# Expert outputs spread to tokens in two fp32r parts with an ungated 0/1 choice, the gate applied in VectorE's addition

**Profile.** The page is one execution under the profiler, slowest core; times in us unless marked ns, Lnnn a source line. Parts: engine busy times, 40 slices in busy tenths (PEclk is TensorE's granted clock), DMA queues, the critical chain, the costliest instruction groups (busy, mean ns, idle before and its releaser), DMA issues.

```text
span 1664.9 us, 21152 instructions
## 1 busy us (share of the span) xinstructions
PE 1581.3 (95%) x7128; PEld 1256.5 (75%) x7128; DVE 1259.1 (76%) x1544; ACT 1060.5 (64%) x1258; POOL 18.7 (1%) x47
## 2 busy tenths in 40 slices
PE   5997999999899779999999999999999999999995
PEld 4776788887777657787787787787777777777783
DVE  5665654544566579889988988998998988988994
ACT  3553444444346347777777777777777777776773
POOL 0010000000001000000000000000000000000000
PEclk9997999999899779999999999999999999999998
DMA  9431555555333139999999998998998998998990
GB/s 324 137 126 64 187 180 179 189 188 177 110 130 103 63 121 331 369 327 332 361 332 331 361 351 310 360 365 298 359 364 299 366 356 299 364 363 304 352 356 27
DMA packets 197578, 437.68 MB, mean 263 GB/s; under 512 B 10132, under 2 KB 26516, under 8 KB 197396
## 3 DMA queue, kind: packets, MB, share of 16 engines
q1 hardware_dynamic: 196516, 433.31, 74.0%
q0 software_dynamic: 1008, 3.67, 0.6%
HBM read 435.91 MB, written 1.05 MB: 262 GB/s over the span
## 4 chain that ended last, share of the span: by engine, by line
PE 85%; DVE 7%; issue 4%; ACT 3%; DMA 1%; DVEq 0%; ACTq 0%; SPq 0%
PE bank L1060 26%; PE bank L1062 25%; PE bank L1061 25%; DVE w_lo L328 2%; PE bank L1293 2%; PE bank L1222 2%; ACT w_hi L323 2%; DVE x_res L992 1%; DVE hid L769 1%; PE bank L1303 1%; PE bank L1157 1%; PE bank L1144 1%; PE bank L1143 1%; DMA const<-in_const 1%; PE bank L1046 1%
## 5 line engine op out<-in xcount | busy, mean ns | idle before, releaser
L328 DVE TENSOR_TENSOR w_lo<-raw,w_hi 128x1024 fp32r<-128x1024 f32 x820 | 989.9, 1223 | 247.5 <-ACT w_hi L323 238.8
L323 ACT CAST w_hi<-raw 128x1024 fp32r<-128x1024 f32 x820 | 854.4, 1050 | 407.4 <-PE bank L1062 403.4
L1060 PE MATMUL bank<-w_hi,hT_hi 128*128 128x512 f32 x1376 | 565.8, 411 | 8.8 <-DVE hT_lo L693 2.6
L1062 PE MATMUL bank<-w_hi,hT_lo 128*128 128x512 f32 x1376 | 547.5, 398 | 0.0
L1061 PE MATMUL bank<-w_lo,hT_hi 128*128 128x512 f32 x1376 | 546.8, 397 | 0.0
L1060 PEld LDWEIGHTS bank<-w_hi,hT_hi 128*128 128x128 f32 x1376 | 261.1, 190 | 87.4 <-issue 15.2
L1062 PEld LDWEIGHTS bank<-w_hi,hT_lo 128*128 128x128 f32 x1376 | 260.7, 189 | 63.5
L1061 PEld LDWEIGHTS bank<-w_lo,hT_hi 128*128 128x128 f32 x1376 | 261.4, 190 | 58.2 <-issue 1.9
L1060 PE MATMUL bank<-w_hi,hidT_hi 128*128 128x512 f32 x560 | 222.9, 398 | 4.2 <-DVE hidT_lo L897 4.2
L1062 PE MATMUL bank<-w_hi,hidT_lo 128*128 128x512 f32 x560 | 221.9, 396 | 0.0
L1061 PE MATMUL bank<-w_lo,hidT_hi 128*128 128x512 f32 x560 | 221.5, 396 | 0.0
(11 more groups left out here) (172 smaller groups left out, 760.1 us busy)
## 6 DMA issues: line engine op xcount, KB each, us to landing
raw<-in_l_we SPq DMA_DIRECT2D x336, 1024.0 KB, 5.1
raw<-in_l_w SPq DMA_DIRECT2D x42, 1024.0 KB, 5.1
raw<-in_l_w_in SPq DMA_DIRECT2D x32, 512.0 KB, 6.9
raw<-in_l_w_in SPq DMA_DIRECT2D x8, 1024.0 KB, 5.5
raw<-in_l_w_out SPq DMA_DIRECT2D x8, 1024.0 KB, 5.0
const<-in_const SPq DMA_DIRECT2D x1, 1168.5 KB, 8.9
x_res<-in_x SPq DMA_DIRECT2D x1, 1024.0 KB, 4.9
gain<-in_l_norm_mix POOLq DMA_DIRECT2D x2, 512.0 KB, 6.7
```

The costliest lines, as they stand in the source:

```text
L323: act.copy(w_hi[:, m % CUT_SLOTS, :], raw_half(m)).then_inc(hi_done, 1)
L328: dve.tensor_tensor(w_lo[:, m % CUT_SLOTS, :], raw_half(m), w_hi[:, m % CUT_SLOTS, :].bitcast(F32), ALU.subtract).then_inc(cut_done, 1)
L1060: pe.matmul(out, a_hi, hi, start=first, stop=False)
L1062: return pe.matmul(out, a_lo, hi, start=False, stop=last)
```

**Starting point.**

- median of 3 executions: 1666.53 us
- lowest, highest: 1660.32, 1666.9 us
- profiled execution, its span: 1664.9 us
- TensorE (PE) busy: 1581.3 us, 95%
- VectorE (DVE) busy: 1259.1 us, 76%
- ScalarE (ACT) busy: 1060.5 us, 64%
- chain that ended last: PE 85%, DVE 7%, issue 4%, ACT 3%, DMA 1%
- DMA over the span: 437.68 MB, 262 GB/s read

**Task.**

```python
def moe_swiglu(h, w_router, we1, we3, we2):
    logits = (x @ w_router).astype(jnp.float32)
    top_val, top_idx = lax.top_k(logits, TOP_K)      # 2 of 8
    gates = jax.nn.softmax(top_val, axis=-1)
    ...
    def body(y, inp):
        tok, g, e = inp
        xb = x_pad[tok]
        hid = jax.nn.silu(xb @ we1[e]) * (xb @ we3[e])
        return y.at[tok].add((hid @ we2[e]) * g[:, None].astype(xb.dtype)), None
```

**Modification.**

`y` is now kept in two fp32r parts: ScalarE's copy rounds to `y_hi`, and VectorE subtracts that from the bank to get `y_lo`. `spread` is the transposed 0/1 choice without the gate, stored as fp32r. Each of the four scatter outputs is the sum of two fp32r matmuls, `spread` by `y_hi` and `spread` by `y_lo`. The gate is applied where VectorE adds a bank to the residual, in one multiply-add with a scalar for each partition. As the scatter in a trip is that of the expert before, the gates lie in an array with a zero column ahead. The two gating products of a trip become one copy of the choice, and `y_lo` needs two more memsets.

```diff
@@ buffers
-        gated = work[:, o:o + TT * CAP].rearrange("p (t c) -> p t c", t=TT)
+        chosen = work[:, o:o + TT * CAP].rearrange("p (t c) -> p t c", t=TT)
         o += TT * CAP
-        spread = work[:, o:o + S]
+        expert_rows = work[0:2 * NE, o:o + S]
         o += S
-        y_sb = work[:, o:o + D]
+        spread = in_work("spread", o, [P, S])
+        o += S
+        y_hi = in_work("y_hi", o, [P, D])
+        o += D
+        y_lo = in_work("y_lo", o, [P, D])
...
-        gate = small[:, 256:272].rearrange("p (t e) -> p t e", t=TT)
+        gate_after = small[:, 320:320 + TT * (NE + 1)].rearrange("p (t e) -> p t e", t=TT)
+        gate = gate_after[:, :, 1:NE + 1]
@@ ScalarE, end of a trip
-                    act.copy(y_sb[:, half * 512:(half + 1) * 512], bank[6 + half][:, :]).then_inc(y_copied, 1)
+                    act.copy(y_hi[:, half * 512:(half + 1) * 512], bank[6 + half][:, :]).then_inc(y_hi_done, 1)
@@ VectorE, gates_and_counts
+                link(dve.memset(gate_after[:, :, 0:1], 0.0))
@@ VectorE, ahead of the trips
-                dve.memset(spread, 0.0).then_inc(spread_ready, 1)
+                dve.memset(spread[:, :].bitcast(F32), 0.0).then_inc(spread_ready, 1)
                 for half in range(2):
-                    dve.memset(y_sb[:, half * 512:(half + 1) * 512], 0.0).then_inc(y_copied, 1)
+                    cols = slice(half * 512, (half + 1) * 512)
+                    dve.memset(y_hi[:, cols].bitcast(F32), 0.0).then_inc(y_hi_done, 1)
+                    dve.memset(y_lo[:, cols].bitcast(F32), 0.0).then_inc(y_done, 1)
@@ VectorE, in a trip
-                def add_scattered(i):
+                def add_scattered(i, before_gate):
...
-                        dve.tensor_tensor(xs, xs, bank[SCATTER_BANKS[item]][:, :], ALU.add).then_inc(scatter_added, 1)
+                        dve.scalar_tensor_tensor(out=xs, in0=bank[SCATTER_BANKS[item]][:, :], scalar=before_gate[t],
+                                                 in1=xs, op0=ALU.mult, op1=ALU.add).then_inc(scatter_added, 1)
+
+                def y_rest(i):
+
+                    for half in range(2):
+                        cols = slice(half * 512, (half + 1) * 512)
+                        dve.wait_ge(y_hi_done, 2 * i + 3 + half)
+                        dve.tensor_tensor(y_lo[:, cols], bank[6 + half][:, :], y_hi[:, cols].bitcast(F32), ALU.subtract
+                                          ).then_inc(y_done, 1)
...
                         if m == 2 * (SCATTER + 1) + CUT_SLOTS:
-                            add_scattered(i)
+                            add_scattered(i, [gate_after[:, t, bass.ds(e, 1)] for t in range(TT)])
                         if m == 2 * SPREAD - CUT_SLOTS:
 
-                            for t in range(TT):
-                                dve.tensor_scalar(
-                                    gated[:, t, :], pick[:, bass.ds(e, 1), t, :].rearrange("p e c -> p (e c)"),
-                                    gate[:, t, bass.ds(e, 1)], None, ALU.mult).then_inc(gated_ready, 1)
+                            dve.tensor_copy(chosen.rearrange("p t c -> p (t c)"),
+                                            pick[:, bass.ds(e, 1), :, :].rearrange("p e t c -> p (e t c)")
+                                            ).then_inc(chosen_ready, 1)
...
+                        if m == 2 * PER_FFN + CUT_SLOTS - 1:
+                            y_rest(i)
                         if not (last and m >= 2 * PER_FFN):
                             cut_lo(dve, 2 * FFN0[1] + m, trip)
@@ TensorE
             def scatter(i):
 
                 pe.wait_ge(spread_ready, i + 1)
-                pe.wait_ge(y_copied, 2 * i + 2)
+                pe.wait_ge(y_done, 2 * i + 2)
                 for item in range(4):
                     t, half = item // 2, item % 2
-                    pe.matmul(bank[SCATTER_BANKS[item]][:, :], spread[:, t * P:(t + 1) * P],
-                              y_sb[:, half * 512:(half + 1) * 512], start=True, stop=True).then_inc(scatter_done, 1)
+                    for part in (y_hi, y_lo):
+                        ins = pe.matmul(bank[SCATTER_BANKS[item]][:, :], spread[:, t * P:(t + 1) * P],
+                                        part[:, half * 512:(half + 1) * 512], start=(part is y_hi), stop=(part is y_lo))
+                    ins.then_inc(scatter_done, 1)
...
-                    pe.wait_ge(gated_ready, per_trip(trip, 2) + 2)
+                    pe.wait_ge(chosen_ready, trip + 1)
```

More of the change, by code:

```diff
@@ L147, in hybrid_trunk, with in_work @@
         gain = sb("gain", [P, D])
+        work_at = -(-nc.sbuf_base // 32) * 32
         work = sb("work", [P, TT * 3 * D + 2 * KD * S])
+        def in_work(name, column, shape):
+            return nc.alloc_sbuf_tensor_at(name, shape, F32R, offset=work_at + 4 * column)
         hid = sb("hid", [P, TT, GROUP])
@@ L158, in hybrid_trunk @@
         wr_cut = sb("w_router_cut", [P, KD, 2, NE], F32R)
-        small = sb("small", [P, 320])
+        small = sb("small", [P, 340])
         idx8 = sb("idx8", [P, TT, 8], U32)
@@ L200, in hybrid_trunk @@
         rstd_x = small[:, 314:316]
-        expert_rows = y_sb[0:2 * NE, 0:S]
         square = hid[:, :, :].rearrange("p t n -> p (t n)")
@@ L265, in hybrid_trunk @@
         scatter_done, scatter_added = sem("scatter_done"), sem("scatter_added")
-        gated_ready, spread_done, spread_ready = sem("gated_ready"), sem("spread_done"), sem("spread_ready")
-        y_copied = sem("y_copied")
+        chosen_ready, spread_done, spread_ready = sem("chosen_ready"), sem("spread_done"), sem("spread_ready")
+        y_hi_done, y_done = sem("y_hi_done"), sem("y_done")
         out_by_act, out_by_dve, out_stored = sem("out_by_act"), sem("out_by_dve"), sem("out_stored")
@@ L1005, in expert @@
                         if m == 2 * (SCATTER + 1) + CUT_SLOTS:
-                            add_scattered(i)
+                            add_scattered(i, [gate_after[:, t, bass.ds(e, 1)] for t in range(TT)])
                         if m == 2 * SPREAD - CUT_SLOTS:
-                            for t in range(TT):
-                                dve.tensor_scalar(
-                                    gated[:, t, :], pick[:, bass.ds(e, 1), t, :].rearrange("p e c -> p (e c)"),
-                                    gate[:, t, bass.ds(e, 1)], None, ALU.mult).then_inc(gated_ready, 1)
+                            dve.tensor_copy(chosen.rearrange("p t c -> p (t c)"),
+                                            pick[:, bass.ds(e, 1), :, :].rearrange("p e t c -> p (e t c)")
+                                            ).then_inc(chosen_ready, 1)
                         if m == 2 * (SPREAD + 1) + CUT_SLOTS:
                             dve.wait_ge(spread_done, trip + 1)
-                            dve.tensor_copy(spread, bank[1][:, 0:S]).then_inc(spread_ready, 1)
+                            dve.tensor_copy(spread[:, :], bank[1][:, 0:S]).then_inc(spread_ready, 1)
+                        if m == 2 * PER_FFN + CUT_SLOTS - 1:
+                            y_rest(i)
                         if not (last and m >= 2 * PER_FFN):
@@ L1024, in experts @@
                 expert(NE - 1, True)
-                add_scattered((NE + 1) * pass_no + NE)
+                add_scattered((NE + 1) * pass_no + NE, [gate_after[:, t, NE:NE + 1] for t in range(TT)])
             experts(0, link)
@@ L1311, in spread_gates @@
                 def spread_gates():
-                    pe.wait_ge(gated_ready, per_trip(trip, 2) + 2)
+                    pe.wait_ge(chosen_ready, trip + 1)
                     pe.wait_ge(scatter_added, 4 * i + 4)
                     for t in range(TT):
-                        ins = pe.transpose(bank[1][:, t * P:(t + 1) * P], gated[:, t, :], ident)
+                        ins = pe.transpose(bank[1][:, t * P:(t + 1) * P], chosen[:, t, :], ident)
                     ins.then_inc(spread_done, 1)
```

**Predicted.** The prediction took steady trips to be bound by ScalarE's and VectorE's chain to hidT_lo, so TensorE's 14 us saving would become wait there, with small effects elsewhere: 1665.5 us, range 1655 to 1675; about 1652 us if the whole saving counted.

**Outcome.** Run time stayed within half a per cent, up by 0.26%.

The changed kernel takes 1669.02 us (median of 20 executions, 1663.49 to 1671.53), the kernel before 1665.03 us (20 executions). The ratio is 1.0026, with a 95% interval of 1.0019 to 1.0034: slower by about 4 us, though TensorE is busy for 13 us less (1568.3 us, was 1581.3 us).

A forecast was written before the change was run, and what follows sets the result against it.

The forecast's parts named there:

- the saved scatter time: About 1.57 us of TensorE work off each of nine scatters, 14 us in all, off the path in steady trips.
- the two subtractions for the low part: On VectorE, 0.69 us each, 1.4 us a trip, falling into 1.14 us of idle time; next cut delayed some 0.2 us.
- the gated addition: On VectorE, replaces an addition over the same elements and should cost the same.
- wait that much longer: TensorE, idle 0.29 us for hidT_lo, should come 1.57 us earlier and wait that much longer; steady trips gain nothing.
- The first trip: Has no such start as steady trips; may gain up to 1.5 us, part of it eaten by the added memsets.
- the last scatter: Changes by a few tenths at most, since the additions behind it set its pace.
- The slower outcome that the prediction named: Multiply-add slower or issued later, subtractions not absorbed: 1.5 us a trip on the path, about 1678 us; chance of slower 0.14.

**Why the prediction was partly right and missed the loss.**

The prediction was 1665.5 us, no change to speak of; the changed kernel took 1669.02 us against 1665.03 us, slower by 0.26%.

- That the saved scatter time can't show in a steady trip was right, and is the reason why nothing was gained. Eight fp32r matmuls took 1.85 us where the fp32 ones had taken about 3.43 us, and TensorE's wait for hidT_lo grew from 0.29 to 2.12 us. (`hidT_lo` is the low part of the transposed hidden values, which VectorE forms; TensorE's next products are written into the bank that it is read from. A trip is that of the loop over the experts, one for each; the steady ones are the six between the first and the last.) What TensorE waits for is a chain of ScalarE's copies and cuts and VectorE's cuts and additions that starts at the trip's end. With VectorE's four additions moved behind hidT_lo and all else as in the changed kernel, the wait was gone, steady trips took 127.15 us where the kernel before needs 128.95 us, and the kernel took 1649.37 us.
- That the two subtractions for the low part would be absorbed was right. VectorE's burst of cuts toward hidT_lo starts 9.16 us after ScalarE's copy of y in both kernels (1130.43 to 1139.59 us before, 1130.07 to 1139.23 us after).
- That the gated addition "should cost the same" as the plain one was wrong. It takes 745 ns against 682 ns, and all four additions lie on the chain to hidT_lo: 0.24 us more in each of six steady trips, 1.45 us in all. With only the gate moved into the additions, and the scatter left in fp32, the trips took 129.2 us and the kernel 1665.86 us, against 1664.54 us of the kernel before as it was run beside it (ratio 1.0006, 0.9994 to 1.0018).
- The step that failed most is that TensorE would just "wait that much longer" and that steady trips so "gain nothing": the longer wait was taken to be free. **The main cause of the loss is the clock that falls behind it.** After 2.1 us of idle time, products in three of the six steady trips of the profile started 0.43 us apart instead of 0.23 us, at a clock granted at half; each such trip lasted 130.75 us instead of 129.2 us, together 4.7 us. With the scatter computed twice, TensorE's wait was back at 0.29 us, no clock fell and every steady trip took 129.2 us, with VectorE's work as in the changed kernel, and the kernel took 1667.66 us. With a still shorter scatter (only the product with the high part of y, four matmuls) the wait was 3.03 us, the clock fell in five of six steady trips, and the kernel took 1675.98 us. The counts of trips are from one profiled execution of each kernel, but the mean granted clock of all executions goes the same way: 0.972 to 0.975 before, 0.968 to 0.973 with the change (median 0.969), 0.972 to 0.975 with the scatter doubled, 0.964 to 0.965 with the high part alone.
- The Trainium skill describes such a fall in "TensorE: Matmul & The Clock Gate", section "HAM oscillation — how this bites in real kernels": where TensorE waits between bursts, its clock is gated down and the next burst starts cold. The trace agrees, with products 0.43 us apart behind the wait that ends at 891.3 us. In the case that the Trainium skill describes there the waits are for a DMA, and longer; here the wait is for VectorE, and 2.1 us of it were enough in three of six trips.
- The first trip was said to have no such wait and to gain up to 1.5 us less the memsets: it gained 0.43 us, as it now has a wait of its own for hidT_lo (1.09 us). The last trip, which was not singled out, gained 1.00 us, with a wait of only 0.41 us. What follows the last trip gained 0.27 us, within the few tenths that were said of the last scatter.
- The slower outcome that the prediction named, a slower multiply-add with subtractions that aren't absorbed, had the first part right, but at 0.24 us a trip, not 1.5 us.

The sum from the first gather to the end, in the order first trip, slower additions, fallen clock, last trip, rest: -0.43 + 1.45 + 4.7 - 1.00 - 0.27 = 4.45 us, beside 3.99 us between the medians.

**What to carry to other kernels.**

An engine that looks busy throughout can be off the path in one stretch of each trip: look there for what its next instruction waits for before counting what a shorter instruction saves. Work taken off an engine that then waits isn't neutral on TensorE; a wait that grows from 0.3 to 2 us can cost the clock, and 1.6 us with it. Shorten the chain that it waits for along with it: the same change with four additions moved three half tiles later on VectorE was 0.95% faster than the kernel before, not 0.26% slower; from the first gather on, where the edits act, its profile is 12.6 us shorter than that of the kernel before. The additions moved without the change were not run; as TensorE waits only 0.29 us a trip in the kernel before, an estimate of their worth alone is some 0.3 us a trip, where the two together gave 1.8 us a trip.

**What the runs showed of the hardware.**

- The granted clock fell in three of six trips after waits of the same length (2.10 to 2.12 us), in five of six after 3.03 us, and in none after 0.3 to 0.5 us. In the first and last trips it fell after a wait of 2.01 us, and not after waits of 0.41, 1.09 and 1.33 us. Behind a wait of 2.09 us ahead of the last scatter its products started 0.43 us apart in the kernel with the additions moved, and 0.23 us apart in the changed kernel. Which steady trips it hits was not the same in both kernels that have such waits; what picks them was not tried.
- A multiply-add with one scalar for each partition, 128x512 from PSUM and SBUF, takes 744 to 747 ns, the plain addition of the same operands 682 ns.
- Doubling TensorE's work in a place where it would have waited made the kernel no slower (1667.66 against 1669.02 us), and taking half of that work away made it slower (1675.98 us).
